# Key projection of a streaming-encoder layer: four blocks turned on TensorE and six taken in plain float32

## The chip, the cores and the metric

One Trainium2 chip, all 8 of its cores. Each core computes 256 of the 2048 tokens, with no communication: what it needs of earlier tokens it computes again. The metric is the device time of the slowest core, in microseconds, the median of the runs. Times inside a run are microseconds from the start of a core's span.

## The reference

One layer (D_MODEL 1024, SEQ 2048, float32). The branch that the change touches is the gated linear attention, whose state at a token sums over everything before it:

```
h = rms_norm(x, g_norm) * (1 + scale) + shift        # scale, shift from silu(c) @ ada_w
qa, ka, va, ga, qb, kb, vb, gb, za, zm = split(h @ w_in)
ya = sliding_window_attention(qa, ka, va, sinks) * silu(ga)
log_alpha = log_sigmoid(za @ w_alpha + b_alpha) / 16
# per chunk of 64 tokens: S_c = decay * S_(c-1) + sum_s (k_s * later decays) v_s^T ; o_t = q_t^T S_chunk(t)
yb = rms_norm(gla(qb, kb, vb, log_alpha), g_head) * silu(gb)
merged = sigmoid(zm_a) * (ya @ w_br_a) + sigmoid(zm_b) * (yb @ w_br_b)
out = rms_norm(x + gate * (merged @ w_out), final_g)
```

## The kernel before, in words

The sequence up to a core's last token is cut into 16 blocks of 128 tokens; a core with a shorter past gets zeros. Blocks are numbered in the order in which they are scanned: 0 is the one nearest to the core's own tokens, 13 the farthest, 14 and 15 are its own. For each block the kernel computes the keys `kb` and the low-rank logits `za` (272 columns together, called `kz`), from them the decay of each key, and then `outer`: the decayed keys times the raw rows of the block, summed over blocks 0 to 13 in four banks of PSUM. The value projection is applied once, to that sum.

A block is fetched twice. `x_cols[s]` holds it with channels on the partitions; it is the stationary operand of the key product (`keys`, line 551). `x_rows[s]` holds it with tokens on the partitions; it is what `outer` (line 637) multiplies and what ScalarE squares (`square`, line 1509) for the norms. The SyncE queue issues nearly all transfers in the order written from line 441 on: scale rows of `ada_w` (4 MB), the key weights, the first column blocks, shift rows (4 MB) and then the remaining blocks. `cols` and `rows` wait for the place in their ring.

Products run as three fp32r products (`three`, line 539): high times high, low times high, high times low. So ScalarE writes a high part (`cols_high`, `key_weights_high`), and VectorE the low part (`cols_low`, `key_weights_low`). A product goes over the 1024 channels in 8 chunks of 128. The weights are multiplied by the row `gscale` first; the shift is added at the end as one row, `kz_row`, which `key_shift` (line 583) computes in plain float32 from the shifts of `shift_of` (line 1015) on VectorE. `keys_read` (line 1113) multiplies a block's result by the norm of its tokens and adds `kz_row`.

The norms of blocks 0 and 1 come from the column blocks: ScalarE squares them (`cols_square`, line 1500) and TensorE sums over partitions (`column_sums`, line 576). Those of the others come from the rows.

The steps of a pair of blocks: `za_transpose`, `decay_logits`, on ScalarE and VectorE the logarithm and its parts (`log_terms`, `log_decay`, `log_decay_high`), `decay_sums` on TensorE, the exponential (`weights`), `weighted_keys`, and then `outer`. Every engine runs its instructions in the order written by hand; TensorE's start is written from line 890 on, VectorE's from line 1074, ScalarE's from line 1588. `spread_c`, at the very start, repeats c over the partitions for the dot products of `dot_c` (line 993).

## Time and profile before

| what | value |
|---|---|
| median of 3 runs | 345.01 us (343.83 to 345.53) |
| the profiled execution | 345.01 us, span of its slowest core (core 2) 343.1 us |
| spans of the eight cores | 342.4, 340.3, 343.1, 338.0, 339.5, 340.6, 340.7, 337.9 us |
| mean granted clock of TensorE, core 0 and core 2 | 0.978 and 0.952 |
| TensorE busy, VectorE busy, ScalarE busy (core 2) | 306.8, 220.7, 169.1 us |
| bytes moved by DMA on core 2 | 62.48 MB |

A row of the timeline gives the start, the duration, the engine, the source line, the operation, what it writes and reads, its shape and how many were merged (x8), and in brackets how long the engine had stood idle before and what ended that. The duration of merged rows runs from the first start to the last end; products overlap, so the next may start before the last has ended. A float32 product is issued as two instructions, a transpose or an fp32r product as one. PEclk is the granted clock of TensorE, 1.00 being full speed.

### The profile page before, as it was taken

The numbers are of one execution on the slowest core, as the hardware profiler recorded it, in microseconds if no ns is written. First come the engines' busy times: TensorE is split into PE (matmuls) and PEld (weight loads), VectorE is DVE, ScalarE is ACT, GpSimd is POOL, SyncE is SP. The second block draws the span as 40 slices with busy tenths as digits, with TensorE's granted clock in tenths as the row PEclk, the third lists the DMA queues.
The fourth block names the chain that finished last, engine by engine and source line by source line (L and its number), as shares of the span: only waits on it lengthen the run. The fifth ranks groups of instructions, "written<-read, shape, count | busy, mean of one in ns | idle before, by whom it ended". The sixth has DMA issues, their size and how long they took to land.

```text
span 343.1 us, 5170 instructions; the slowest of 8 cores (337.9 to 343.1 us)
## 1 busy us (share of the span) xinstructions
PE 306.8 (89%) x1990; PEld 258.7 (75%) x1990; DVE 220.7 (64%) x460; ACT 169.1 (49%) x317; POOL 27.0 (8%) x31
## 2 busy tenths in 40 slices
PE   4076979999989999999999899899999999799991
PEld 3075968676756666668997678788899999799791
DVE  2749976854597898954665865728665514655834
ACT  4316139956375564634534665425635625534412
POOL 0000000000000000000001011100000000556132
PEclk9555899999999999999999989999999999999998
DMA  7999999659775897000706520077062496375103
GB/s 211 327 320 318 323 342 334 217 158 299 221 228 168 213 308 274 2 1 3 232 19 241 143 104 0 2 246 235 13 241 70 188 285 230 154 246 182 63 2 122
DMA packets 17420, 62.48 MB, mean 182 GB/s; under 512 B 1986, under 2 KB 2676, under 8 KB 17140
## 3 DMA queue, kind: packets, MB, share of 16 engines
q1 hardware_dynamic: 16836, 60.78, 53.2%
q10 hardware_dynamic: 560, 1.38, 1.5%
q8 instruction: 16, 0.26, 0.3%
q14 instruction: 8, 0.07, 0.1%
HBM read 61.10 MB, written 1.05 MB: 181 GB/s over the span
## 4 chain that ended last, share of the span: by engine, by line
PE 63%; DVE 16%; DMA 7%; ACT 7%; issue 3%; POOL 2%; SPq 1%; POOLq 0%; DVEq 0%; ACTq 0%
PE bank L541 16%; PE bank L543 15%; PE bank L542 15%; PE bank L650 8%; DMA ada_scale<-in_ada_t 6%; DVE w_lo L1170 4%; DMA w_raw<-in_w_panels 2%; ACT w_hi L1538 1%; DVE ada_scale L995 1%; PE bank L633 1%; PE bank L587 1%; DVE gate_tiles L995 1%; DVE xt_lo L1039 1%; ACT squares L1514 1%; POOL m_lo L517 1%
## 5 line engine op out<-in xcount | busy, mean ns | idle before, releaser
L1170 DVE TENSOR_TENSOR w_lo<-w_raw,w_hi 128x1024 fp32r<-128x1024 f32 x52 | 63.1, 1243 | 42.3 <-ACT w_hi L1538 42.2
L1538 ACT ACTIVATE w_hi<-w_raw 128x1024 fp32r<-128x1024 f32 x52 | 53.2, 1052 | 7.8 <-DMA w_raw<-in_w_panels 7.6
L541 PE MATMUL bank<-h_hi,w_hi 128*128 128x256 f32 (+1 forms) x192 | 56.3, 293 | 0.1
L543 PE MATMUL bank<-h_hi,w_lo 128*128 128x256 f32 (+1 forms) x192 | 54.7, 285 | 0.0
L542 PE MATMUL bank<-h_lo,w_hi 128*128 128x256 f32 (+1 forms) x192 | 54.7, 285 | 0.0
L541 PEld LDWEIGHTS bank<-h_hi,w_hi 128*128 128x128 f32 x192 | 36.7, 191 | 1.1 <-issue 0.8
L542 PEld LDWEIGHTS bank<-h_lo,w_hi 128*128 128x128 f32 x192 | 36.7, 191 | 0.3 <-issue 0.2
L543 PEld LDWEIGHTS bank<-h_hi,w_lo 128*128 128x128 f32 x192 | 36.7, 191 | 0.0
L541 PE MATMUL bank<-wkz_hi,xt_hi 128*128 128x272 f32 x96 | 30.8, 321 | 4.1 <-DVE wkz_lo L1012 3.6
L543 PE MATMUL bank<-wkz_hi,xt_lo 128*128 128x272 f32 x96 | 29.8, 311 | 0.0
L542 PE MATMUL bank<-wkz_lo,xt_hi 128*128 128x272 f32 x96 | 29.8, 310 | 0.0
L650 PE MATMUL bank<-xr_raw,kd 128*128 128x512 f32 x64 | 28.9, 594 | 0.2
L541 PEld LDWEIGHTS bank<-wkz_hi,xt_hi 128*128 128x128 f32 x96 | 20.2, 211 | 5.4 <-DVE wkz_lo L1012 4.2
L506 POOL TENSOR_TENSOR gt_lo<-gt_plain,gt_hi 128x512 fp32r<-128x512 f32 x4 | 5.1, 1286 | 209.8 <-ACT gt_hi L1678 209.8
L650 PEld LDWEIGHTS bank<-xr_raw,kd 128*128 128x128 f32 x64 | 11.6, 190 | 12.2 <-issue 12.1
L542 PEld LDWEIGHTS bank<-wkz_lo,xt_hi 128*128 128x128 f32 x96 | 20.3, 212 | 0.0
L543 PEld LDWEIGHTS bank<-wkz_hi,xt_lo 128*128 128x128 f32 x96 | 20.2, 210 | 0.0
L541 PE MATMUL bank<-y_hi,w_hi 128*128 128x256 f32 x64 | 18.2, 285 | 1.9 <-DVE tmp L1368 1.9
L541 PE MATMUL bank<-w_hi,h_hi 128*128 128x512 f32 x48 | 19.6, 407 | 0.0
L543 PE MATMUL bank<-w_hi,h_lo 128*128 128x512 f32 x48 | 18.8, 391 | 0.0
L542 PE MATMUL bank<-w_lo,h_hi 128*128 128x512 f32 x48 | 18.7, 389 | 0.0
L542 PE MATMUL bank<-y_lo,w_hi 128*128 128x256 f32 x64 | 18.1, 283 | 0.0
(247 smaller groups left out, 671.6 us busy)
## 6 DMA issues: line engine op xcount, KB each, us to landing
w_raw<-in_w_panels SPq DMA_DIRECT2D x52, 512.0 KB, 6.3
xt_raw<-in_x_cols SPq DMA_DIRECT2D x12, 512.0 KB, 11.3
xr_raw<-in_x_rows SPq DMA_DIRECT2D x12, 512.0 KB, 9.0
gate_tiles<-in_ada_t SPq DMA_DIRECT2D x8, 512.0 KB, 7.5
ada_shift<-in_ada_t SPq DMA_DIRECT2D x3, 1024.0 KB, 18.2
ada_scale<-in_ada_t SPq DMA_DIRECT2D x2, 1024.0 KB, 14.9
xt_raw_more<-in_x_cols SPq DMA_DIRECT2D x4, 512.0 KB, 6.6
h_raw<-in_x_own SPq DMA_DIRECT2D x1, 1280.0 KB, 7.6
```

Source lines behind the costliest of these rows:

```text
L506: T(gt_lo[:, 2 * t:2 * t + 2], gt_plain[:, 2 * t:2 * t + 2], gt_hi[:, 2 * t:2 * t + 2].bitcast(F32), ALU.subtract).then_inc(gt_ready, 1)
L517: T(m_lo[:, n, :], tmp[:, b, :NT], m_hi[:, n, :].bitcast(F32), ALU.subtract).then_inc(m_ready, 1)
L541: mm(o, a_hi, b_hi, start=start, stop=False)
L542: mm(o, a_hi, b_lo, start=False, stop=False)
L543: return mm(o, a_lo, b_hi, start=False, stop=stop)
L587: last = mm(z[:, :KZ], shift[:, k:k + 1].to_broadcast([P, P]), wkz_raw[:, k, :], start=k == 0, stop=k == KB - 1)
L633: mm(c_acc[:], later_r[:], part, start=p == 0 and part is hi, stop=False, skip_group_check=True)
L650: last = mm(o, kd_of(p)[:, i, a], rows_of(s)[:, b], start=s == 0, stop=s == PREFIX - 1)
L995: V.scalar_tensor_tensor(tile, tile, 0.5, c_silu[:], ALU.mult, ALU.mult, accum_out=mod[:, at:at + 1]).then_inc(done, 1)
L1039: V.tensor_tensor(cols_low_of(s).rearrange("p k n -> p (k n)"), cols_raw_of(s), cols_high_of(s).rearrange("p k n -> p (k n)").bitcast(F32) ...
L1170: V.tensor_tensor(w_lo[:, r], w_raw[:, r], w_hi[:, r].bitcast(F32), ALU.subtract).then_inc(w_ready, 1)
L1538: A(w_hi[:, q % RING], w_raw[:, q % RING], ACT.Copy).then_inc(w_hi_ready, 1)
```

## The change

- Blocks 0 to 3 are no longer fetched as columns. Their rows are fetched where the columns were, and `turn` transposes them on TensorE into two banks of PSUM, from where ScalarE copies them into the column ring (`turned_cols`). `x_rows` of these blocks is then not fetched again later.
- Keys of blocks 0 to 5 are one plain float32 product of the unsplit block with `wkz_plain`, the scaled weights unsplit. The high and low parts of the weights are made from `wkz_plain` afterwards and used from block 6 on.
- `column_sums` and `cols_square` are gone; ScalarE squares the rows of blocks 0 to 3 too, and `rms_pair` of pairs 0, 1 and 2 replaces `rms_first` and the pairs that followed.
- ScalarE, not VectorE, writes the three masks, `half_g`, `all_r` and `kz_row`.
- Block 4's keys go to a third bank of the later sums. The order of TensorE, VectorE and ScalarE at the start is rewritten.

```diff
@@ queue of SyncE
-            cols(0)
+            rows(0)
             ada(ada_scale, 1, scale_loaded, 2)
             ada(ada_scale, 1, scale_loaded, 3)
             ada(ada_scale, 1, scale_loaded, 4)
-            cols(1)
+            rows(1)
             ada(ada_shift, 0, shift_loaded, 0)
-            cols(2)
+            rows(2)
...
-            cols(3)
+            rows(3)
             for i in range(2, len(ADA_TILES)):
                 ada(ada_shift, 0, shift_loaded, i)
-            cols(4)
-            cols(5)
-            for s in (2, 3, 4, 5, 0, 1):
+            for s in range(TURNED, PLAIN):
+                cols(s)
+            for s in range(TURNED, PLAIN):
                 rows(s)
@@ keys
+                    if s < PLAIN:
+                        last = mm(key_bank(s)[:, :KZ], cols_raw_of(s)[:, k * P:(k + 1) * P], wkz_plain[:, k, :], start=k == 0, stop=k == KB - 1)
+                    else:
+                        last = three(key_bank(s)[:, :KZ], cols_high_of(s)[:, k, :], cols_low_of(s)[:, k, :],
+                                     wkz_hi[:, k, :], wkz_lo[:, k, :], k == 0, k == KB - 1)
@@
-            def column_sums(s):
-
-                pe.wait_ge(cols_squared, s + 1)
+            def turn(s):
+
+                pe.wait_ge(*rows_landed(s))
+                if s:
+                    pe.wait_ge(plain_ready, s)
                 for k in range(KB):
-                    last = mm(c_acc[:, s:s + 1], xr_raw[:, 2 + s, k * P:(k + 1) * P], ones[:, 0:1], start=k == 0, stop=k == KB - 1)
-                last.then_inc(cols_summed, 1)
+                    last = nc.tensor.transpose(g_acc[2 + k // 4][:, (k % 4) * P:(k % 4 + 1) * P], rows_of(s)[:, k * P:(k + 1) * P], ident)
+                last.then_inc(turned, 1)
@@ order of TensorE
             spread_c()
-            column_sums(0)
-            keys(0)
-            keys(1)
-            column_sums(1)
-            keys(2)
+            turn(0)
+            keys(0, range(0, 4))
+            turn(1)
+            keys(0, range(4, KB))
+            keys(1, range(0, 4))
+            turn(2)
+            keys(1, range(4, KB))
+            keys(2, range(0, 4))
             key_shift(range(0, 4))
+            turn(3)
+            keys(2, range(4, KB))
             keys(3, range(0, 4))
             key_shift((4, 5))
-            keys(3, range(4, 7))
+            keys(3, range(4, KB))
             key_shift((6, 7))
-            keys(3, (7,))
+            keys(4, range(0, 4))
+            za_transpose(0)
+            keys(4, range(4, KB))
             pe.wait_ge(consts_loaded, 16 * CONSTS)
             pe.wait_ge(masks_ready, 1)
-            za_transpose(0)
             decay_logits(0)
-            keys(4)
-            keys(5, range(0, 4))
+            keys(5, range(0, 6))
             decay_sums(0)
-            keys(5, range(4, KB))
+            keys(5, range(6, KB))
@@ order of VectorE
-            cols_low(0)
             scale_of(2)
             scale_of(3)
-            key_weights_low(2)
-            key_weights_low(3)
             scale_of(4)
-            key_weights_low(4)
-            cols_low(1)
             shift_of(0)
-            cols_low(2)
+            for i in range(2, len(ADA_TILES)):
+                key_weights_low(i)
             dve.wait_ge(consts_loaded, 16 * CONSTS)
             dve.wait_ge(w_al_hi_ready, 1)
...
             shift_of(1)
-            cols_low(3)
-            for i in range(2, len(ADA_TILES)):
-                shift_of(i)
-            rms_first()
+            rms_pair(0)
+            shift_of(2)
+            shift_of(3)
+            shift_of(4)
+            rms_pair(1)
...
-            dve.wait_ge(kzrow_full, 1)
-            V.tensor_copy(kz_row[:], z[:, :KZ]).then_inc(kzrow_ready, 1)
             dve.wait_ge(kzrow_ready, 1)
-            keys_read(0)
-            keys_read(1)
-            cols_low(4)
+            for s in range(TURNED):
+                keys_read(s)
             low_rank(0)
-            cols_low(5)
             log_decay(0)
-            rms_pair(1)
-            keys_read(2)
-            keys_read(3)
+            rms_pair(2)
+            keys_read(4)
             weighted_keys(0)
@@ ScalarE
+            def turned_cols(s):
+
+                act.wait_ge(turned, s + 1)
+                if s == TURNED - 1:
+                    act.wait_ge(scale_summed, KB)
+                for half in range(2):
+                    last = A(cols_raw_of(s)[:, half * 512:(half + 1) * 512], g_acc[2 + half][:], ACT.Copy)
+                last.then_inc(plain_ready, 1)
...
+            key_weights(0)
+            key_weights(1)
+            square(0)
+            turned_cols(0)
             key_weights_high(0)
             key_weights_high(1)
...
+            key_weights(2)
+            key_weights(3)
+            turned_cols(1)
+            key_weights(4)
+            square(1)
+            for i in range(2, len(ADA_TILES)):
+                key_weights_high(i)
+            turned_cols(2)
             low_rank_weights()
...
+            square(2)
+            seed_pair(0)
+            masks()
+            square(3)
+            turned_cols(3)
+            seed_pair(1)
+            act.wait_ge(kzrow_full, 1)
+            A(kz_row[:], z[:, :KZ], ACT.Copy).then_inc(kzrow_ready, 1)
             low_rank_high(0)
-            square(2)
+            square(4)
             log_terms(0)
-            square(3)
+            square(5)
             log_decay_high(0)
```

`PLAIN` is 6 and `TURNED` is 4. `key_weights` writes `wkz_plain` (scaled by `gscale`), `key_weights_high` copies from it, `key_weights_low` subtracts the two.

## Rows read from the trace of the kernel before

**Rows 1.** The page, core 2: busy us, share of the span, instructions of each engine.

```profile
PE 306.8 (89%) x1990; PEld 258.7 (75%) x1990; DVE 220.7 (64%) x460; ACT 169.1 (49%) x317; POOL 27.0 (8%) x31
```

**Rows 2.** Waits of TensorE, whole span: us in total, times, longest.

```profile
PE bank L580 <- ACT xr_raw L1503: 11.5, 1, 11.5
PE bank L541 <- DVE wkz_lo L1012: 3.6, 2, 2.5
...
PE bank L541 <- DVE xt_lo L1039: 0.4, 1, 0.4
```

**Rows 3.** Windows, core 2: length; busy us (instructions) by engine; PEclk; DMA share, GB/s.

```profile
32.00:37.00 5.00, 4.91 (x22) 4.86 (x22) 4.83 (x14) 2.03 (x4) 0.00 (x0) 0.50 1.02 291
37.00:43.00 6.00, 6.00 (x48) 5.92 (x47) 5.82 (x10) 0.47 (x2) 0.00 (x0) 0.98 1.01 332
```

**Rows 4.** Second column block's issue; its and the third's size, us to landing.

```profile
4.66 0.74 SPq L416 DMA_DIRECT2D xt_raw<-in_x_cols  x1
...
xt_raw<-in_x_cols SPq DMA_DIRECT2D x1, 512.0 KB, 21.8
...
xt_raw<-in_x_cols SPq DMA_DIRECT2D x1, 512.0 KB, 24.8
```

**Rows 5.** Timeline of TensorE, core 2, 3 to 60 us.

```profile
3.53 3.46 PE L571 MATMUL bank<-tables,small 128*128 128x128 f32 x16 [3.53 <-DVE small L1082]
18.51 3.58 PE L580 MATMUL bank<-ones,xr_raw 128*128 128x1 f32 x16 [11.52 <-ACT xr_raw L1503]
...
39.24 0.37 PE L541 MATMUL bank<-wkz_hi,xt_hi 128*128 128x272 f32 x1
...
42.35 2.00 PE L587 MATMUL bank<-wkz_raw,small 128*128 128x272 f32 x8
...
50.57 0.38 PE L600 MATMUL bank<-tables,kz 128*16 128x128 f32 x2 [1.38 <-DVE kz L1115]
52.03 0.47 PE L609 MATMUL bank<-w_al,zaT 81*128 81x256 f32 x2 [1.08 <-DVE zaT L1119]
...
57.14 0.50 PE L633 MATMUL bank<-la_hi,later_r 128*128 128x512 f32 x1
...
59.99 3.67 PE L650 MATMUL bank<-xr_raw,kd 128*128 128x512 f32 x8
```

**Rows 6.** Timeline of TensorE, core 2: four transposes of 128x128.

```profile
179.82 0.60 PE L742 MATMUL bank<-tables,vT 128*128 128x128 f32 x4
```

**Rows 7.** Timeline of ScalarE, core 2.

```profile
5.61 0.60 ACT L1497 ACTIVATE c_silu<-bank 128x512 f32<-128x512 f32 x1 [2.43 <-PE bank L571]
...
31.73 0.83 ACT L1552 ACTIVATE w_al<-w_al_raw 17x256 fp32r<-17x256 f32 x2
32.57 0.42 ACT L1554 ACTIVATE w_al_hi<-w_al_raw 17x256 fp32r<-17x256 f32 x1
...
54.70 1.04 ACT L1514 ACTIVATE squares<-xr_raw 128x1024 f32<-128x1024 f32 x1
...
58.16 0.60 ACT L1583 ACTIVATE weight<-bank 128x512 f32<-128x512 f32 x1 [0.33 <-PE bank L634]
```

**Rows 8.** Window, core 0, columns as in rows 3.

```profile
18.00:28.00 10.00, 8.27 (x37) 8.06 (x37) 8.02 (x18) 4.86 (x8) 0.00 (x0) 1.00 0.97 320
```

**Rows 9.** Timeline of VectorE, core 2: first and last of `shift_of(1)`.

```profile
36.86 1.22 DVE L995 SCALAR_TENSOR_TENSOR ada_shift<-ada_shift,c_silu 128x1024 f32<-128x1024 f32 x1
...
39.34 0.16 DVE L1021 TENSOR_TENSOR small<-small,tables 128x2 f32<-128x2 f32 x1
```

**Rows 10.** Core 4: a wait of TensorE in 40 to 60 us, and windows.

```profile
PE bank L600 <- DVE kz L1115: 1.6, 1, 1.6
...
48.00:50.00 2.00, 1.76 (x8) 1.79 (x9) 1.32 (x2) 1.94 (x5) 0.00 (x0) 0.59 1.04 358
50.00:52.00 2.00, 2.00 (x12) 2.00 (x11) 0.69 (x1) 1.97 (x5) 0.00 (x0) 0.55 0.98 348
```

**Rows 11.** Timeline of TensorE, core 0: its first `outer`.

```profile
58.84 3.67 PE L650 MATMUL bank<-xr_raw,kd 128*128 128x512 f32 x8
```

More of the change, by code:

```diff
@@ L75 @@
 ORDER += [("out", n) for n in range(len(PIECES))]
-RMS_FIRST = 2
+TURNED = 4
+PLAIN = 6
 SQUARES_EARLY = 8
-SQUARE_ORDER = [*range(RMS_FIRST, SQUARES_EARLY), *range(PREFIX, BLOCKS), *range(SQUARES_EARLY, PREFIX)]
+SQUARE_ORDER = [*range(SQUARES_EARLY), *range(PREFIX, BLOCKS), *range(SQUARES_EARLY, PREFIX)]
 RMS_ORDER = [s // 2 for s in SQUARE_ORDER[::2]]
+KEY_READS = {5: 2, 6: 1, 7: 6}
 BLOCK_ORDER = [*range(PREFIX - 1, -1, -1), *range(BLOCKS - 1, PREFIX - 1, -1)]
@@ L150, in build @@
     own_rows = place("own_rows", [P, TB, D], at=h_at)
+    wkz_plain = place("wkz_plain", [P, KB, KZ], at=h_hi_at)
+    assert size_of([P, TB, D]) <= h_hi_at - h_at and size_of([P, KB, KZ]) <= size_of([P, KB, NTH])
+    early_squares = place("early_squares", [P, D], at=scan_at + 12 * D)
     put = packer(scan_at, scan_rows_at)
@@ L345, in key_bank @@
     def key_bank(s):
-        return g_acc[s - 2] if 2 <= s < KEY_LEAD else acc[s % 2]
+        return g_acc[s - 2] if 2 <= s <= TURNED else acc[s % 2]
     def la_of(p):
@@ L1070, in rms_pair @@
                 dve.wait_ge(xr_squared, 2 * order + 2)
-                rms(p, order + 2, ssq_x)
-                dve.wait_ge(rs_ready, order + 2)
+                rms(p, order + 1, ssq_x)
+                dve.wait_ge(rs_ready, order + 1)
             V.memset(ones[:], 1.0)
@@ L1174, in splits @@
                     w_low(q)
-            dve.wait_ge(kzrow_full, 1)
-            V.tensor_copy(kz_row[:], z[:, :KZ]).then_inc(kzrow_ready, 1)
             dve.wait_ge(kzrow_ready, 1)
-            keys_read(0)
-            keys_read(1)
-            cols_low(4)
+            for s in range(TURNED):
+                keys_read(s)
             low_rank(0)
-            cols_low(5)
             log_decay(0)
-            rms_pair(1)
-            keys_read(2)
-            keys_read(3)
+            rms_pair(2)
+            keys_read(4)
             weighted_keys(0)
-            rms_pair(2)
             low_rank(1)
-            keys_read(4)
             keys_read(5)
@@ L1513, in square @@
                     act.wait_ge(xr_squared, before)
-                A(squares[:], rows_of(s), ACT.Square, accum_out=ssq_x[:, s:s + 1]).then_inc(xr_squared, 1)
+                if s == TURNED:
+                    act.wait_ge(scale_summed, KB)
+                A((early_squares if s < TURNED else squares)[:], rows_of(s), ACT.Square, accum_out=ssq_x[:, s:s + 1]).then_inc(xr_squared, 1)
             def rms_seed(p, sums_of, n=2):
@@ L1544, in key_weights_high @@
                     act.wait_ge(gscale_ready, k + 1)
-                    A(wkz_hi[:, k, :], wkz_raw[:, k, :], ACT.Copy, scale=gscale[:, k:k + 1]).then_inc(wkz_hi_ready, 1)
+                    A(wkz_plain[:, k, :], wkz_raw[:, k, :], ACT.Copy, scale=gscale[:, k:k + 1]).then_inc(wkz_scaled, 1)
+            def key_weights_high(i):
+                for k in ADA_TILES[i]:
+                    act.wait_ge(wkz_scaled, k + 1)
+                    A(wkz_hi[:, k, :], wkz_plain[:, k, :], ACT.Copy).then_inc(wkz_hi_ready, 1)
             def low_rank_weights():
```

94 lines of the change are left out of this document (33 added, 61 removed).

## The prediction

> **What bounds the kernel now.** I read the busy shares first: TensorE has work for 89% of the span, and no other engine comes near it [rows 1]. The reader is to see next, in the waits of TensorE, that its idle time lies almost wholly ahead of block 1: 11.5 us until the first squares of a column block are there and 3.6 us for split key weights [rows 2]. The windows of the clock then show a second loss at the same place: in 32 to 37 us the granted clock is 0.50, which is 1.2 of 2.4 GHz, and in 37 to 43 us it is 0.98 [rows 3]. From the first `outer` at 59.99 us [rows 5] to the end of the 343.1 us span lie 283.1 us that this change leaves as they are but for the arrival of data. So all of the argument is: when does the first `outer` (block 0) start, and when do the keys of block 6 start behind it. The issue and landing of the next two column blocks [rows 4] and the TensorE timeline [rows 5] answer it. The execution with this span took 345.01 us, so 1.9 us lie outside it; 345.01 is also the median of the runs shown.
>
> **The start of TensorE.** `column_sums` goes and `turn` takes its place. A turn is 8 transposes of 128x128 float32, which no row of before shows on this data. Nearest are four transposes of the values, 0.60 us for x4 with 0.27 for the last one's own length: 0.11 us each, 0.9 us a turn at the full clock [rows 6]. That is the low bound and the value I take; the high one is a float32 product of 128 columns in two instructions, 0.216 us each at half clock (`spread_c`) [rows 5], so 1.7 us a turn at full clock. At half clock I take 1.7 us. Turn 0 runs as soon as rows(0) lands, at about 16.5, ScalarE copies both halves out (two of 0.60 us overlapping, 1.1 us [rows 7]), and keys 0 starts at 19.7 instead of behind the column sums, which end at 18.51 + 3.58 = 22.1 [rows 5].
>
> The plain key product is float32 with 272 columns, as `key_shift` is: 8 instructions for 4 chunks in 2.00 us with an own length of 0.39, so 0.23 an instruction and 0.455 us a chunk [rows 5]. A split block is 42.35 - 39.24 = 3.11 us, 0.39 a chunk [rows 5]. A plain block is 3.64 us, so six blocks cost TensorE 3.2 us more at full clock; four turns cost 3.5; the two column sums return half of 3.58 each, 3.6. TensorE thus has about 3 us more work, and it can win only by doing work in the 11.5 us it idled.
>
> How much of that it gets is set by rows(1). It takes the place of cols(1) in the queue of SP, is issued at 4.66 and lands 21.8 us later, at 26.5 [rows 4]; the bytes ahead of it are the same. rows(2), issued 1.3 us later, takes the place of cols(2) and its 24.8 us: 30.8 [rows 4]. Turn 0 and half of keys 0 are done by 23.3 even at half clock (19.7 + 4 x 0.91), then TensorE stands until 26.5. In other words 3.2 us of the new early work are bought and then lost to a transfer.
>
> From 26.5 on it is unbroken. Before, TensorE was busy 4.91 of 5 us from 32 on and the clock rose at 37, 5 us after [rows 3]; I take 4.5 us here, a rise at 31.0, with bounds 26.5 (core 0 kept 1.00 over 18 to 28 us [rows 8]) and 31.5. Turn 1 ends 28.2; 2.8 us at half clock are 3.1 chunks; the other 0.9 of keys 0 end at 31.4, half of keys 1 at 33.2, turn 2 (its rows are there) at 34.1.
>
> **The new wait for the shift.** Here is the step that I think decides. ScalarE does `low_rank_weights` only behind `turned_cols(2)`, and VectorE, in order, waits for it before `shift_of(1)`. So: 34.1, copies 1.1, low-rank weights 0.83 + 0.42 less overlap = 1.2 [rows 7], VectorE's subtraction for w_al about 0.4, as ScalarE's copy of the same operand, shift_of(1) from 36.86 to 39.50 in before, 2.64 us [rows 9]. That sums to 39.7 with handovers. TensorE has half of keys 1, half of keys 2 and shift chunks 0 and 1 meanwhile, 10 chunks = 4.55 us, and stands from 38.65 to 39.7: 1.05 us. Behind it on VectorE queue rms_pair(0), 1.2 us, and the shifts 4 to 7; they end about 46, ahead of their use.
>
> From 39.7 TensorE has 2 shift chunks, turn 3, halves of keys 2, 3, 3 and 4, four shift chunks, za_transpose, half of keys 4: 26 chunks x 0.455 + 0.9 + 0.3 = 13.0 us. `decay_logits(0)` starts at 52.7, where before had 52.03 [rows 5]. The 1.38 and 1.08 us waits ahead of it in before are gone, filled by keys 4; that is the gain of the change, and the work above has eaten it.
>
> **The new wait for the decay.** From decay_logits to decay_sums before needs 57.14 - 52.03 = 5.1 us: three functions, a square of 1.04 us and its readout in the way, the high part, the low part [rows 5, 7]. ScalarE has the same order in the new kernel. Before, 12 split chunks, 4.7 us, covered it; now six plain ones, 2.73 us, and the logits, 0.3. TensorE stands 2.0 us and sums start at 57.8. From there before needs 2.85 us to `outer` (the exponentials [rows 7], the weighted keys). Now VectorE has rms_pair(2) and keys_read(4) in that stretch too, about 1.6 us, but sums and exponentials (0.60) take as long, so both lie beside them; I take 2.7 us, half a microsecond of it idle on TensorE. `outer` starts at 60.5 against 59.99: +0.5.
>
> **What follows.** cols(6) and the rest reach SBUF about 6 us earlier, since four blocks of 512 KB are fetched once; the only wait this can remove is 0.4 us for xt_lo ahead of keys 6 [rows 2]. Net +0.1 us. VectorE loses six splits and the masks, ScalarE gains copies: neither is the last arrival at a wait other than those two, so I cost these at nothing; if the ScalarE work were uncovered it would be the mask copies, five of 128 columns and less, under the 0.42 of 256 [rows 7] each, at most 2 us together ahead of turned_cols(3), which has some 2 us to spare. The DMA that is freed costs and gives nothing behind 64 us, as TensorE has no wait on a transfer there.
>
> **The clock behind the new wait.** Core 4 shows what a stretch of waits costs. It waited 1.6 us for the same keys and a second time behind them, then had a granted clock of 0.59 and 0.55 over 48 to 52 us [rows 10]: (0.41 + 0.45) x 2 = 1.7 us of TensorE lost. Core 2 waited 1.38 and 1.08 us there [rows 5] and its clock did not fall. The new wait of 2.0 us is longer than any of these, though it stands nearly alone (0.5 us follow); I count a fall as likely on some cores and not on all. The time is that of the slowest of eight cores. Core 0 ended 342.4, 0.7 us ahead of core 2, though its `outer` came 1.15 us earlier, 58.84 [rows 11]: what follows takes it as long, and the new waits bring both to `outer` at nearly one time. If one of them takes the fall and the other does not, the end moves by 1.7 less a part of the distance between them; I take +1.2. Sum: 345.0 + 0.1 + 1.2 = 346.3.
>
> **Rivals.** (1) Forecast, the gain is eaten by the two waits and one fall of the clock: 346.3, own range 344.8 to 347.5, chance 0.45. (2) Slower: the turns do not hold the clock up as products do. For: the column sums of one column, 3.58 us long, did not raise it [rows 5]. Against: 8 transposes move 128 columns each. Place: turn 3 stands right behind the wait at 38.65, so wait and turn would be 2 us without products; price a second fall of 1.7 us, or a rise 1 to 2 us later at half that. It decides from a fall of the clock between 38 and 45 us. 346.3 + 1.7 = 348.0, chance 0.24. The Trainium skill, "TensorE: Matmul & The Clock Gate", "Part 4: PE-mode transpose", states that a transpose does not count as busy for the clock as a product does; by that rule this rival holds. No row of before shows transposes alone for long enough to tell. (3) Faster: the clock is already up when turn 1 starts, as core 0 held 1.00 over 18 to 28 us [rows 8]. Then turn 2 ends 1.3 to 1.7 us earlier, all that follows moves with it, and if no core falls: 343.4; with squares a little earlier out of the decay's way, 342.8. Chance 0.22. Against: core 2 was at 0.50 as late as 37 us [rows 3]. (4) Nothing changes: the waits come out under 1.6 us and no core's clock falls, 345.1. Chance 0.09.
>
> **How the numbers follow.** A measurement of this kernel tells 0.5%, 1.7 us, from no change: below 343.3 is faster, above 346.7 slower. Rival 3 gives faster 0.17 and same 0.05; the forecast same 0.29, slower 0.16; rival 2 slower 0.22, same 0.02; rival 4 same 0.09. Together 0.17, 0.45, 0.38. The range for 8 in 10 is 343.0 to 348.4: from within rival 3 to rival 2, with the high price of a turn (two on the path ahead of 34.1 and one behind, +0.8 each at full clock) partly inside. The forecast is 346.3.
>
> **What would show it.** Right: keys 0 starts near 19.7, TensorE idles about 3 us until rows(1); a wait of about 1 us in key_shift released by VectorE's shift; a wait of about 2 us of decay_sums on la_lo; no wait ahead of decay_logits; `outer` near 60.5; 0.455 us a plain chunk. Wrong: `outer` before 59, a turn of more than 1 us at full clock, w_al_hi not the last arrival of VectorE's wait near 36, or a fall of the clock on all cores or on none.

## The result and the profile after

The changed kernel takes 343.14 us in the median of 20 runs, the kernel before beside it 344.77 us (20 runs). The ratio is 0.996 with a 95% interval of 0.9942 to 0.9978: 1.4 us or 0.4% faster (the medians differ by 1.6 us), inside the 0.5% that the prediction called no change. The forecast was 346.3, 0.4% slower: the change moved the time the other way, and the interval does not reach 1. 343.14 lies at the lower end of the forecast's range. Some executions here have one die at a lower clock and are longer by over 10 us; no number below is from them, unless it says which cores it takes.

The profiled execution took 342.9 us, with the span of its slowest core, core 4, at 341.1 us. First the engines' busy times on the page, which answer to [rows 1]:

```profile
PE 307.4 (90%) x1942; PEld 254.3 (75%) x1942; DVE 211.5 (62%) x448; ACT 171.7 (50%) x335; POOL 28.5 (8%) x31
```

TensorE has as much to do as before. Its waits, core 4 of after (us in total, times, longest), which answer to [rows 2]:

```profile
PE bank L591 <- DMA xr_raw<-in_x_rows: 8.6, 2, 8.3
...
PE bank L598 <- DVE small L1034: 1.8, 1, 1.8
...
PE bank L642 <- DVE la_lo L1130: 1.5, 1, 1.5
...
PE bank L569 <- ACT xt_raw L1496: 1.2, 1, 1.2
PE bank L569 <- ACT wkz_plain L1539: 0.8, 1, 0.8
...
PE bank L659 <- issue: 0.5, 1, 0.5
```

Both waits that the prediction named are there (L598 is `key_shift`, L642 `decay_sums`), and the one for the low part of block 6 is gone. The timeline of TensorE on the same core, which answers to [rows 5]:

```profile
17.26 1.97 PE L591 MATMUL bank<-tables,xr_raw 128*128 128x128 f32 x8 [8.31 <-DMA xr_raw<-in_x_rows]
20.40 3.99 PE L569 MATMUL bank<-wkz_plain,xt_raw 128*128 128x272 f32 x8 [1.17 <-ACT xt_raw L1496]
24.64 1.82 PE L591 MATMUL bank<-tables,xr_raw 128*128 128x128 f32 x8 [0.25 <-DMA xr_raw<-in_x_rows]
...
31.07 1.04 PE L591 MATMUL bank<-tables,xr_raw 128*128 128x128 f32 x8
31.95 3.83 PE L569 MATMUL bank<-wkz_plain,xt_raw 128*128 128x272 f32 x16
35.62 1.08 PE L598 MATMUL bank<-wkz_raw,small 128*128 128x272 f32 x4
38.52 1.18 PE L598 MATMUL bank<-wkz_raw,small 128*128 128x272 f32 x4 [1.82 <-DVE small L1034]
39.53 1.04 PE L591 MATMUL bank<-tables,xr_raw 128*128 128x128 f32 x8
...
51.43 0.61 PE L620 MATMUL bank<-w_al,zaT 81*128 81x256 f32 x2
51.87 2.92 PE L569 MATMUL bank<-wkz_plain,xt_raw 128*128 128x272 f32 x12
56.33 0.50 PE L642 MATMUL bank<-la_hi,later_r 128*128 128x512 f32 x1 [1.54 <-DVE la_lo L1130]
...
58.95 3.67 PE L659 MATMUL bank<-xr_raw,kd 128*128 128x512 f32 x8 [0.51 <-issue]
...
62.69 0.29 PE L540 MATMUL bank<-wkz_hi,xt_hi 128*128 128x272 f32 x1
```

Turn 0 takes 1.97 us at half clock, turns 2 and 3 take 1.04 at full. Turn 1 starts at 24.64, when its rows land, not at 26.5. The windows of core 4 (columns as in [rows 3]) show where the clock rose and that it stayed up across both waits:

```profile
20.00:26.00 6.00, 5.35 (x15) 3.86 (x16) 5.16 (x11) 2.56 (x7) 0.00 (x0) 0.50 0.98 324
26.00:35.00 9.00, 8.19 (x41) 6.55 (x40) 6.18 (x18) 7.14 (x16) 0.00 (x0) 0.99 0.98 328
35.00:42.00 7.00, 5.18 (x27) 4.09 (x26) 5.17 (x14) 4.33 (x15) 0.00 (x0) 1.00 1.00 342
42.00:56.00 14.00, 12.79 (x58) 10.22 (x56) 7.60 (x22) 6.28 (x15) 0.00 (x0) 1.00 0.87 273
56.00:62.00 6.00, 5.16 (x17) 2.91 (x18) 5.57 (x16) 4.40 (x7) 0.00 (x0) 1.00 0.88 305
```

One core does not explain the time of the slowest of eight. Start of the first `outer` and of keys 6 on each core, from the eight timelines:

| | first `outer`, cores 0 to 7 | mean | keys 6, mean and latest |
|---|---|---|---|
| before | 58.84 57.41 59.99 58.51 57.13 58.30 58.26 56.97 | 58.18 | 62.55, 64.29 |
| after | 58.41 57.61 57.63 58.26 58.95 58.34 58.96 58.50 | 58.33 | 62.08, 62.70 |

In the mean `outer` is 0.15 us later; keys 6 follows 3.74 us behind it where before had 4.3 to 4.5, so it is 0.47 earlier. The eight cores now lie within 1.35 us of each other where they lay within 3.0, and the latest keys 6 is 1.6 us earlier. Their granted clocks differ in the same place. Before, the clock rose behind the column sums between 27.3 and 37.3 us on the seven cores whose records reach back that far, was at 0.5 again on three (0, 3, 7) between 30.5 and 35, and on three (0, 1, 4) between 48.3 and 54.6, behind the waits of 1.6 and 1.1 us ahead of `za_transpose` and `decay_logits`. Core 0 of before had both falls:

```profile
30.70:34.00 3.30, 3.30 (x17) 3.30 (x16) 3.02 (x7) 1.49 (x4) 0.00 (x0) 0.50 1.00 340
...
51.20:54.50 3.30, 3.30 (x16) 3.30 (x16) 0.87 (x2) 3.21 (x7) 0.00 (x0) 0.50 1.01 319
```

After, it rose between 24 and 29.5 us on the six cores with such a record and fell on none before 195. One such fall costs 1.7 us: what is missing from 1.00, summed over windows of 1 us. The spread that is left has another source: cores 4 and 6, the latest to `outer` in after, waited 1.8 us in `key_shift` where five others waited 0.92.

### The profile page after: what moved, and what is told of

Same layout as the page of the kernel before. It is cut to its first block, busy times and chain, and to the rows that moved or that the text cites. A ratio compares the mean times of both kernels' runs of the same rounds, so it can differ in the third digit from the quotient of the medians.

```text
span 341.1 us, 5078 instructions; the slowest of 8 cores (337.2 to 341.1 us)
## 1 busy us (share of the span) xinstructions
PE 307.4 (90%) x1942; PEld 254.3 (75%) x1942; DVE 211.5 (62%) x448; ACT 171.7 (50%) x335; POOL 28.5 (8%) x31
## 3 DMA queue, kind: packets, MB, share of 16 engines
HBM read 59.00 MB, written 1.05 MB: 176 GB/s over the span
## 4 chain that ended last, share of the span: by engine, by line
PE 64%; DVE 13%; DMA 7%; ACT 5%; SPq 4%; issue 3%; POOL 2%; POOLq 0%; DVEq 0%; ACTq 0%
PE bank L540 14%; PE bank L542 14%; PE bank L541 14%; PE bank L659 9%; DMA ada_shift<-in_ada_t 6%; DVE w_lo L1167 3%; PE bank L569 3%; SPq L424 2%; DMA w_raw<-in_w_panels 2%; ACT w_hi L1532 1%; POOL m_lo L516 1%; PE bank L642 1%; SPq L451 1%; DVE gate_tiles L1009 1%; SPq L412 1%
## 5 line engine op out<-in xcount | busy, mean ns | idle before, releaser
L569 PE MATMUL bank<-wkz_plain,xt_raw 128*128 128x272 f32 x80 | 21.9, 423 | 2.0 <-ACT xt_raw L1496 1.2
L569 PEld LDWEIGHTS bank<-wkz_plain,xt_raw 128*128 128x128 f32 x80 | 15.6, 204 | 6.0 <-ACT xt_raw L1496 1.6
L542 PE MATMUL bank<-y_hi,w_lo 128*128 128x256 f32 x64 | 18.1, 283 | 0.0
L540 PE MATMUL bank<-wkz_hi,xt_hi 128*128 128x272 f32 x56 | 16.3, 290 | 0.0
L542 PE MATMUL bank<-wkz_hi,xt_lo 128*128 128x272 f32 x56 | 16.2, 289 | 0.0
L541 PE MATMUL bank<-wkz_lo,xt_hi 128*128 128x272 f32 x56 | 16.1, 288 | 0.0
```

Source lines behind the costliest of these rows:

```text
L540: mm(o, a_hi, b_hi, start=start, stop=False)
L541: mm(o, a_hi, b_lo, start=False, stop=False)
L542: return mm(o, a_lo, b_hi, start=False, stop=stop)
L569: last = mm(key_bank(s)[:, :KZ], cols_raw_of(s)[:, k * P:(k + 1) * P], wkz_plain[:, k, :], start=k == 0, stop=k == KB - 1)
```

## The experiments

Spans in the table are means over the compared executions: that of all eight cores, and that of the slowest core. Kernels of one group shared a chip and the runs of before.

| kernel | runs | eight cores | slowest | ratio to before, 95% |
|---|---|---|---|---|
| before (first group) | 6 | 340.4 | 343.5 | |
| after_again | 8 | 339.2 | 341.4 | 0.9957 (0.9925 to 0.9989) |
| after_lowrank | 9 | 338.3 | 340.9 | 0.9948 (0.9910 to 0.9985) |
| before_busy | 7 | 340.3 | 343.0 | 0.9983 (0.9921 to 1.0045) |
| before (second group) | 10 | 341.1 | 344.0 | |
| after_decay | 11 | 338.6 | 341.1 | 0.9920 (0.9878 to 0.9963) |
| after_both | 5 | 338.0 | 340.3 | 0.9889 (0.9840 to 0.9938) |
| after_wait3 | 7 | 341.7 | 344.2 | 1.0009 (0.9976 to 1.0042) |
| before_wide | 10 | 340.1 | 342.4 | 0.9943 (0.9915 to 0.9972) |
| before (third group) | 9 | 341.3 | 344.1 | |
| both_again | 6 | 338.6 | 340.4 | 0.9886 (0.9858 to 0.9913) |
| masks_vector | 6 | 340.0 | 342.2 | 0.9937 (0.9909 to 0.9965) |
| before_turns | 4 | 341.5 | 344.4 | 1.0012 (0.9975 to 1.0049) |

**after_again: is the gain luck?** The changed kernel, no edit.

> The changed kernel itself, for the other runs to stand beside on one chip. Its first profile has the first outer at 57.6 to 59.0 us over the cores (before: 57.0 to 60.0) and the keys of block 6 at 61.4 to 62.7 (before 61.3 to 64.3). Theory C (clock and spread): the clock of TensorE rises at 24 to 29.5 us and falls on no core before 180 us, so every profile shows keys 6 below 63 and the ratio to before is 0.994 to 0.998. Rival L (luck of one profile): the profile of before had an unusually late core; then this one shows keys 6 up to 64 and a ratio of 0.998 to 1.003.

The same ratio, first `outer` at 58.12 in the mean (57.49 to 59.04), latest keys 6 at 62.79, and no fall of the clock between its rise and 194 us on any core. The table splits the gain: 1.2 us over all cores, and 0.8 us more on the slowest, whose distance to the mean shrinks from 3.1 to 2.2. The second part leans on one execution of before at 348.54 us, one of six. Over the 25 executions of before in the three groups the distance is 2.9 us, over 27 of the changed kernel, those of the first measurement among them, 2.3: 0.6 us. So about two thirds of the gain are in the mean of the cores and one third in their spread.

**plain_only and plain_again: the plain products alone.** The kernel before with keys 0 to 5 as one plain product; column fetches, `cols_square` and `column_sums` stay.

```diff
+                    if s < PLAIN:
+                        last = mm(key_bank(s)[:, :KZ], cols_raw_of(s)[:, k * P:(k + 1) * P], wkz_plain[:, k, :], start=k == 0, stop=k == KB - 1)
+                    else:
                         last = three(...)
```

> Before with one part of the change: the keys of blocks 0 to 5 as plain float32 products of the unsplit column blocks and unsplit scaled weights, blocks fetched as before, column sums kept, masks on VectorE. Theory P (the splits were the cost): the waits for split weights and blocks (3.6 us, 0.5 us) and the wait ahead of decay_logits shrink, TensorE pays 3.2 us more for six plain blocks, and the ratio to before is 0.996 to 0.999, as good as the whole change. Rival T (the turned blocks are what starts TensorE early and so lifts its clock): the column sums keep the clock at half until 28 us or later, plain products cost 0.5 us a block more, and the ratio is 1.000 to 1.006.

> The kernel of plain_only once more: the kernel before with keys 0 to 5 as plain float32 products, blocks 0 to 3 still fetched twice and summed by columns. Theory P (the plain products alone would have given the gain, since they take the splits off VectorE): ratio to the kernel before 0.993 to 0.997, as the whole change. Theory T (without the turns TensorE still does the one-column sums, its clock falls between 42 and 52 us on several cores, and the 0.455 us a chunk instead of 0.39 is not paid back): spans of 339 to 343, ratio 1.000 to 1.006.

No ratio is taken for these two; I compare the single cores at over 0.94 of mean clock. In the group of plain_again their mean span is 341.12 us (36 spans) against 341.15 (118) for before; in that of plain_only 339.9 (30) against 340.1 (180). Each of the two differences is known to about 0.4 us, so the plain products alone do not give the 1.2 us of the mean. What they do to the slowest of eight, these single cores can't tell. Waits of TensorE, plain_again, core 1, 14 to 64 us:

```profile
PE bank L592 <- ACT xr_raw L1505: 10.3, 1, 10.3
PE bank L612 <- DVE kz L1119: 1.4, 1, 1.4
PE bank L599 <- DVE small L1032: 1.0, 1, 1.0
PE bank L621 <- DVE zaT L1123: 1.0, 1, 1.0
```

TensorE still idles 10.3 us ahead of the column sums (L592), the pair of waits of 1.4 and 1.0 us ahead of `za_transpose` and `decay_logits` is back, and behind it the clock fell at 50 us on two of cores 0 to 5. In the profile of plain_only, cores 0 to 3, 6 and 7, the wait in `key_shift` is 1.6 to 2.5 us. Behind it the clock fell on three of the six (waits of 1.86, 2.36 and 2.48 us), and on two more at 49 us, behind the pair. Core 2 of plain_only:

```profile
41.78 1.57 PE L599 MATMUL bank<-wkz_raw,small 128*128 128x272 f32 x4 [1.86 <-DVE small L1032]
...
42.50:45.80 3.30, 3.30 (x9) 2.41 (x8) 2.73 (x12) 0.00 (x0) 0.00 (x0) 0.50 0.98 346
```

Theory T had foreseen falls between 42 and 52 us on several cores; its ratio was not measured.

**before_busy, before_turns, before_wide: is it the clock?** All three are the kernel before with TensorE kept at work in its early idle time. before_busy puts 40 float32 products of 128 columns behind `spread_c`, before_turns 80 transposes there; before_wide has the 40 products, column sums 128 columns wide, and 5 and 4 products ahead of `za_transpose(0)` and `decay_logits(0)`.

```diff
             spread_c()
+            for i in range(40):
+                mm(z[:, 0:P], ones[:], ident, start=True, stop=True)    # before_turns: 80 times nc.tensor.transpose(z[:, 0:P], ones[:], ident)
...
-                    last = mm(c_acc[:, s:s + 1], xr_raw[:, 2 + s, k * P:(k + 1) * P], ones[:, 0:1], start=k == 0, stop=k == KB - 1)
+                    last = mm(c_acc[:, s:s + P], xr_raw[:, 2 + s, k * P:(k + 1) * P], ones[:], start=k == 0, stop=k == KB - 1)
```

(The second hunk and the 5 and 4 products are in before_wide alone.)

> Before with 40 extra float32 products of 128 columns into an unused bank between spread_c and the first column sums, results not read: they fill TensorE's idle 7 to 18.5 us. Theory C (what the change gains is the clock): the clock rises before 14 us and stays, column sums take 1.8 us instead of 3.58, keys 0 to 3 run at full speed, the first outer comes 1.5 to 3 us earlier, ratio 0.991 to 0.996. Rival W (the waits for scale rows and shift rows set the time, whatever the clock): the first outer moves by less than 0.7 us, ratio 0.998 to 1.001.

> As before_busy (the kernel before with filler behind spread_c), but the filler is 80 float32 transposes of 128x128, of 0.11 us each at full clock and 0.21 at half, 8.8 to 17 us in all, into an accumulator that is free then. If transposes raise the clock, it is up on all or most cores by 12 to 16 us and the later fillers take 0.11 us each; the first column sums follow at the full clock. If they don't (the Trainium skill, TensorE: Matmul & The Clock Gate, Part 4: PE-mode transpose), all 80 take 0.21 us, 17 us in all, and the clock stays at 0.5 until products have followed, past 24 us. My forecast: they raise it, as the changed kernel's clock rose at 24 to 29.5 us among turns.

> The kernel before with TensorE kept at work in its early waits and no other change: 40 filler float32 products of 128 columns behind spread_c, the column sums made as products of 128 columns (a matrix of ones for the one column), and 5 and 4 filler products ahead of za_transpose(0) and decay_logits(0), all into accumulators that are free then. Theory C (the kernel before is slow on its slowest core because the clock there rises late or falls again, and the change's gain is that it does neither): the clock is up from 12 to 20 us and falls on no core before 60 us; the eight first outer products lie within 1.5 us instead of 3.0; the latest keys 6 is at or below 62.7 (before 64.3), ratio 0.991 to 0.997. Theory W (the waits for the rows of scale and shift and the split of the key weights set these times whatever the clock): spread and latest keys 6 as before (3 us, 64.3), ratio 0.999 to 1.001 or slower by the fillers that reach past a wait.

Do transposes hold the clock? Windows of core 1 of before (the idle engine), then a row and a window of core 1 of before_turns; the window holds transposes and nothing else:

```profile
8.00:12.00 4.00, 0.00 (x0) 0.00 (x0) 3.38 (x7) 1.71 (x2) 0.00 (x0) 0.91 1.03 352
12.00:16.00 4.00, 0.00 (x0) 0.00 (x0) 2.14 (x7) 0.68 (x2) 0.00 (x0) 0.50 0.94 305
```

```profile
8.23 9.04 PE L893 MATMUL bank<-tables,ones 128*128 128x128 f32 x80
...
12.00:16.00 4.00, 4.00 (x39) 4.00 (x38) 2.75 (x7) 0.16 (x1) 0.00 (x0) 1.00 0.98 296
```

80 transposes in 9.04 us are 0.11 us each, at a granted clock of 1.00, where the idle core fell to 0.50 at 11 us. The 80 take 8.9 to 10.1 us on the eight cores, and once up, the clock stayed up through them on every one. It rose at 7.6 to 10.4 us, on three cores (2, 4 and 6) 1.2 to 2.5 us after the transposes had begun. Whether they or the products of `spread_c` ahead of them raised it, this run does not show.

What happens at the column sums? In before_busy the clock was down again by 21.7 us on seven of eight cores (all but core 3; the profile's cores 4 to 7 show only the levels 0.50 and 1.00 before 53 us). The idle time ahead of the sums was only 0.8 us on core 1, 0.6 on core 7 and 0.2 on core 4. In before_turns, with 2.0 to 3.1 us of idle time there, it was down by 22.6 on all eight. In before_wide, with the same 40 products ahead, 1.5 to 3.4 us of idle time and sums of 128 columns, it was still up at 25 us on six of eight. Core 1 of before_busy, then core 5 of before_wide:

```profile
19.00:21.00 2.00, 1.68 (x14) 1.68 (x14) 1.62 (x2) 0.27 (x1) 0.00 (x0) 0.91 1.06 344
21.00:22.00 1.00, 1.00 (x6) 1.00 (x6) 1.00 (x3) 0.00 (x0) 0.00 (x0) 0.50 0.94 205
```

```profile
19.00:21.00 2.00, 1.16 (x10) 1.17 (x11) 1.11 (x1) 0.78 (x1) 0.00 (x0) 1.00 1.03 342
21.00:22.00 1.00, 1.00 (x11) 1.00 (x11) 1.00 (x2) 0.00 (x0) 0.00 (x0) 1.00 0.98 311
```

before_wide lost the clock later all the same, at 25.6 to 30.7 us behind its waits of up to 3.3 us for `wkz_lo`, and had it back by 36; "falls on no core before 60" was wrong. From 36 us to 190 it did not fall on any. Its first `outer` products lie within 1.7 us of each other (57.08 to 58.76; expected 1.5) and the latest keys 6 is at 63.05 (expected 62.7, before 64.29). It gains 1.0 us in the mean span and 1.6 on the slowest core without any of the change's parts: a steadier clock alone is worth about as much as the change (1.2 and 2.1 in the first group). before_busy and before_turns, whose clock was lost at the sums and which keep the pair of waits, show no gain. For before_busy the interval still allows the change's.

The pair of waits can be followed through all profiles. Where it stands, the clock fell behind it on 3 of 8 cores of before, 3 of 8 of before_turns, one of cores 0 to 3 of before_busy, and the cores of the plain kernels named above. In the seven profiles without it and without a wait of over 2.6 us (after, after_again, after_lowrank, after_decay, after_both, both_again, masks_vector: 56 cores) the clock fell on no core between its rise and 190 us.

**after_lowrank: what does key_shift wait for?** `low_rank_weights` ahead of `turned_cols(2)` on ScalarE.

```diff
-            turned_cols(2)
             low_rank_weights()
+            turned_cols(2)
```

> The changed kernel with ScalarE's low-rank weights ahead of the third turned copy instead of behind it. The prediction held that VectorE waits for these weights before the second shift and so makes TensorE wait in key_shift (0.9 to 1.8 us in the profile). Theory as predicted: the wait in key_shift shrinks by 0.9 us or more and the time by 0.2%. Rival D (the shift rows land last: VectorE stood 0.93 us for the transfer behind the low-rank weights): the wait in key_shift shrinks by 0.5 us at most on most cores and the time is that of the changed kernel within 0.1%.

The wait ahead of the second part of `key_shift` is gone or at 0.2 to 0.4 us on seven cores and 1.59 us on core 5. On cores 0, 3 and 7 a wait of 0.4 to 1.5 us stands ahead of it instead, for block 2's columns, which ScalarE now copies later. VectorE's timeline shows the two cases, core 4 of after and core 5 of after_lowrank:

```profile
34.47 0.42 DVE L1102 TENSOR_TENSOR w_al<-w_al_raw,w_al_hi 17x256 fp32r<-17x256 f32 x1 [2.46 <-ACT w_al_hi L1554]
35.81 1.23 DVE L1009 SCALAR_TENSOR_TENSOR ada_shift<-ada_shift,c_silu 128x1024 f32<-128x1024 f32 x1 [0.93 <-DMA ada_shift<-in_ada_t]
```

```profile
31.87 0.42 DVE L1102 TENSOR_TENSOR w_al<-w_al_raw,w_al_hi 17x256 fp32r<-17x256 f32 x1 [0.70 <-ACT w_al_hi L1554]
34.89 1.23 DVE L1009 SCALAR_TENSOR_TENSOR ada_shift<-ada_shift,c_silu 128x1024 f32<-128x1024 f32 x1 [2.61 <-DMA ada_shift<-in_ada_t]
```

Both are in the way: first `w_al_hi`, as predicted, and right behind it the shift rows' transfer, which the prediction did not have. On five cores of the changed kernel the wait is 0.92 us, set by `w_al_hi` alone; where it is longer the transfer was late too. First `outer` comes at 57.72 in the mean, 0.4 us ahead of after_again. The ratios of the two, 0.9948 and 0.9957, are not told apart by their intervals of 0.3% and more, so the expected 0.2% of time is neither shown nor excluded.

**after_decay and after_wait3: the wait for the decay.** The first gives the wait more cover: `za_transpose(0)` comes two chunks earlier, and `decay_logits(0)` has three chunks of keys 4 and six of keys 5 behind it (the text below says five and six). The second has none of these moves: it takes three chunks of cover away from the changed kernel (the comment in the diff has it).

```diff
-            keys(3, range(4, KB))
+            keys(3, range(4, 6))
             key_shift((6, 7))
-            keys(4, range(0, 4))
+            keys(3, range(6, KB))
+            keys(4, range(0, 2))
             za_transpose(0)
-            keys(4, range(4, KB))
+            keys(4, range(2, 5))
...
             decay_logits(0)
+            keys(4, range(5, KB))
             keys(5, range(0, 6))      # after_wait3 alone: range(0, 3), and range(3, KB) behind decay_sums
             decay_sums(0)
```

> The changed kernel with TensorE's order around the decay chain moved: za_transpose(0), decay_logits(0) and decay_sums(0) are issued two to three chunks of key products earlier or with more of them behind, so that five chunks of keys 4 and six of keys 5 lie between decay_logits and decay_sums (before: six of keys 5 alone). No work is added or left out. Theory A (the 1.54 us wait for la_lo ahead of decay_sums is a real cost that three more chunks of cover take away): decay_logits starts about 1.2 us earlier (50.2 instead of 51.4), the wait is 0.6 us or less, the first outer product comes 0.8 to 1.2 us earlier on every core, the latest keys 6 at 61.7 to 62.0 instead of 62.7, and the ratio to the kernel before is 0.991 to 0.994. Theory B (the chain from decay_logits over the decay to the first outer product sets the time, and the chain itself starts when its inputs are ready): a wait of 1 us or more shows up ahead of za_transpose or decay_logits instead, the outer products stay at 58 to 59, ratio 0.996.

> The changed kernel with three chunks of keys 5 moved from ahead of decay_sums to behind it: nothing is added or left out, the wait for la_lo grows by their 3 x 0.455 = 1.4 us to about 2.9 us. Theory C (one wait of this length makes the clock fall, which at 1.5 us it did not): the granted clock falls to 0.5 behind the wait on most cores, the first outer product comes earlier by the three chunks (it no longer stands behind them) but each product after it takes twice its time until the clock is back, keys 6 starts 1.4 + 1 to 2 us later than 62.1, latest 65 or more, ratio to the kernel before 1.002 to 1.006. Theory D (a single wait costs only itself, the falls of the kernel before had another cause, as several waits near each other or the column sums): the clock stays at 1.0, keys 6 is 1.4 us later (63.5), ratio 0.999 to 1.001.

after_decay, core 4:

```profile
37.51 1.18 PE L598 MATMUL bank<-wkz_raw,small 128*128 128x272 f32 x4 [0.92 <-DVE small L1036]
...
49.15 0.51 PE L620 MATMUL bank<-w_al,zaT 81*128 81x256 f32 x2
49.50 4.29 PE L569 MATMUL bank<-wkz_plain,xt_raw 128*128 128x272 f32 x18
54.21 0.50 PE L642 MATMUL bank<-la_hi,later_r 128*128 128x512 f32 x1 [0.42 <-DVE la_lo L1132]
...
56.83 3.67 PE L659 MATMUL bank<-xr_raw,kd 128*128 128x512 f32 x8 [0.52 <-issue]
```

The wait falls from 1.54 to 0.43 us on every core. From the start of `key_shift` to `outer` the cores with a 0.92 us wait in it take 21.32 us against 22.43: 1.11 us, all of it a gain in this stretch, as Theory A had it. The first `outer` of this profile is all the same no earlier than in after_again, 58.08 against 58.12 in the mean, since the clock rose only at 30 to 32 us on cores 1, 2 and 5 and the shift wait was 2.0 and 2.5 us on cores 3 and 7. The latest keys 6 is 63.47 instead of the expected 62. The gain stands in the times: a ratio of 0.992.

after_wait3, core 0, the wait in TensorE's timeline and the window behind it; then the same window on core 2, which waited just as long:

```profile
55.57 0.80 PE L642 MATMUL bank<-la_hi,later_r 128*128 128x512 f32 x1 [2.92 <-DVE la_lo L1130]
...
55.00:59.00 4.00, 3.43 (x10) 2.81 (x11) 2.79 (x10) 1.75 (x3) 0.00 (x0) 0.57 0.70 217
```

```profile
55.00:59.00 4.00, 3.98 (x18) 3.10 (x19) 2.30 (x10) 1.64 (x4) 0.00 (x0) 1.00 0.70 230
```

The clock fell behind the 2.92 us wait on two of eight cores (0 and 6), and on core 1 behind its 1.91 us wait of `key_shift`, at 39.5. So neither theory held whole: a single wait costs itself (keys 6 is 1.7 us later in the mean than in after, 1.4 of it the wait), and on some cores a fall. With eight cores and the slowest counting, "some" is enough: the slowest core is 0.2 us behind that of its before, the changed kernel's 2.1 us ahead.

**masks_vector: the masks and the key row back on VectorE.**

```diff
 (VectorE, behind w_al)
+            V.tensor_copy(later_r[:], later)
+            V.tensor_copy(upto_r[:], upto)
+            V.tensor_copy(suffix_r[:], suffix)
+            V.tensor_scalar(half_g, half_g, 0.5, None, ALU.mult)
+            V.tensor_scalar(all_r[:], ones[:], 1.0 / 16.0, None, ALU.mult).then_inc(masks_ready, 1)
```

> The changed kernel with one part undone: the five masks and the key row are copied by VectorE again, where the kernel before had them. VectorE gets 5 + 1 short copies of 0.1 to 0.4 us each, ScalarE loses them. Theory off-path (as predicted: these copies lie beside other work): first outer products at 58.1 to 58.4 in the mean, ratio to the kernel before 0.995 to 0.997, no difference to the change. Theory on-path: VectorE's small rows are what key_shift waits for (0.9 to 1.8 us), so 0.3 to 1 us of copies ahead of them makes that wait longer by as much: mean outer 58.7 to 59.3, ratio 0.998 to 1.000.

On core 4 VectorE now starts the five copies at 34.63 and shift 1 at 35.23, and TensorE stands for it:

```profile
35.10 0.22 DVE L1107 TENSOR_SCALAR all_r<-ones 128x128 fp32r<-128x128 f32 x1
35.23 1.22 DVE L1009 SCALAR_TENSOR_TENSOR ada_shift<-ada_shift,c_silu 128x1024 f32<-128x1024 f32 x1
...
37.93 1.18 PE L598 MATMUL bank<-wkz_raw,small 128*128 128x272 f32 x4 [1.52 <-DVE small L1034]
```

The wait is 1.52 us on seven cores instead of 0.92, `key_shift` to `outer` 23.05 us instead of 22.43, first `outer` at 59.13 in the mean: the 0.6 us of copies lie on the path. Its ratio of 0.9937 is not worse than the change's in the other groups, which the interval of 0.3% does not tell apart; the trace shows the step, the times do not.

**after_both and both_again: the two reorders together.** The edits are those of after_decay and after_lowrank; what moves in the second is ScalarE's `low_rank_weights`, not VectorE's as the text below has it.

> The order of after_decay, and VectorE's low_rank_weights ahead of turned_cols(2) as in after_lowrank. Theory A: the two gains add, about 0.4 us from the key_shift wait (mean first outer product 57.7 against 58.1 in the two runs that there are) and 0.8 to 1.2 us from the decay_sums wait: mean first outer product 56.6 to 57.0, ratio to the kernel before 0.988 to 0.993. Theory B (what one wait gives is taken by the next, since the small rows of scale and shift land when they land): mean outer 57.5 or later, ratio 0.994 to 0.996.

> The kernel of after_both once more, on a chip where the changed kernel's variants run beside it: mean first outer product 56.6 to 57.7, ratio to the kernel before 0.988 to 0.994 if its gain over the change (0.9957 and 0.996 in two measurements) is real; 0.995 to 0.997 if the 0.989 of the first run was made by few undisturbed runs.

0.9889 and 0.9886: on two chips the slowest core is 3.7 us ahead of before, where the change alone has 2.1. First `outer` comes at 57.50 and 57.29 in the mean; core 2 of both_again waits, between 21 and 62 us, for nothing longer than 0.8 us. This version is 1.1% faster than before, in two groups. The changed kernel did not run beside it; by the ratios, 0.989 against 0.996, it is ahead of that by 0.7%. Neither theory held whole for after_both: its mean `outer` of 57.50 is where B had it, its ratio where A had it. Some of the gain thus lies behind `outer` or in other executions than the profiled one.

## Why the prediction missed

**Right, with the measured value.** A plain chunk is 0.457 us (1.83 from 40.41 to 42.24 for four; 0.455). A turn takes 1.04 us at full clock and 1.97 at half (0.9 and 1.7, both some 14% low). Keys 0 starts at 20.4 (19.7). The wait of `key_shift` comes from VectorE's shift behind `w_al_hi` and is 0.92 us on five cores (1.05); on cores 4 and 6, with 1.8 us, the shift rows' landing at 35.8 us came last. No wait stands ahead of `decay_logits`. From the second part of `key_shift` to `decay_logits` 12.9 us pass (13.0), from there to `decay_sums` 4.9 (5.1), to `outer` 2.6 (2.7). The wait for `la_lo` is 1.54 (2.0). The wait of keys 6 is gone: `outer` to keys 6 is 3.74 us, 0.55 less than on core 2 before (0.4).

**The first step that failed: "rows(1) ... lands 21.8 us later, at 26.5", and with it "a rise at 31.0".** Turn 1 started at 24.0 to 25.5 us on the eight cores. The 26.5 was the landing on core 2, the latest of eight before. The clock rose on core 4 at 26, with the rows there and no 3 us gap ahead. That sets turn 2's end at 32.1 instead of 34.1 and the second part of `key_shift` at 38.5 instead of 39.7. That is 1.2 us; the stretches behind it are 0.1, 0.2 and 0.1 us shorter than in the sum, so `outer` is at 58.95 and not 60.5, 1.5 us.

**The second: "I take +1.2" for a fall behind the new wait.** No core of two profiles fell behind 1.54 us, and none behind a `key_shift` wait of up to 1.82. The mechanism exists. Single waits of 1.86 to 2.52 us ahead of 62 us, in plain_only, after_wait3 and after_decay, were followed by a fall on four of nine cores, those of 2.92 us on two of eight. The prediction had charged it to a wait of 2.0 us that came out at 1.54. Together 1.5 + 1.2 is 2.7 of the 3.2 us between 346.3 and 343.14; the other half us lies behind `outer`, where core 4 took 282.15 us to the end of its span and the sum had 283.1 - 0.4.

**The signs of being wrong.** All four that the prediction named came. `outer` was before 59 us on every core (57.61 to 58.96), a turn took 1.04 us at full clock, `w_al_hi` was not the last arrival on two cores, and the clock fell on no core behind the new waits.

**Which rival came nearest.** Rival 3, at 343.4: turn 2 earlier by about 2 us and no core's clock falling. But not by its condition or its evidence. The clock was not up when turn 1 started on core 4 (0.50 at 24.64 us, risen at 26.2); on cores 3 and 6 it was, by 0.5 and 1.0 us. The 1.00 of [rows 8] is core 0 ahead of its first clock record, at about 27 us. Its column sums, from TensorE's timeline of before, core 0, 19 to 24 us:

```profile
19.43 3.57 PE L580 MATMUL bank<-ones,xr_raw 128*128 128x1 f32 x16 [10.61 <-ACT xr_raw L1503]
```

That is the half-clock pace of core 2's 3.58 us [rows 5]; at the full clock the same 16 took 1.95 us in before_turns and before_busy. A granted clock should be held against the duration of an instruction whose full-clock time is known.

The fall that Rival 2 foresaw is refuted by before_turns and by turn 3, which stands behind a wait of up to 1.82 us and brought no fall. The Trainium skill, "TensorE: Matmul & The Clock Gate", "Part 4: PE-mode transpose", says that a transpose does not count as busy for the clock as a product does. The traces disagree for float32 transposes: in before_turns the granted clock was 1.00 over 8 us that held nothing else.

**What the sum left out.** It followed core 2, the slowest of one execution, and asked what moves its `outer`. The mean of the eight hardly moved there (+0.15 us). What moved is the spread, and the stretch from `outer` to the end, by 1.4 us in the mean: 0.6 of it up to keys 6, 0.8 behind. The kernel before drew a late rise (cores 2, 5 and 6) or a fall of the clock on every core, a fall at 1.7 us each, and the slowest core is one that drew badly. The parts of the change that touch this are the turns: they end the one-column sums, and the new order lets keys 4 fill the two waits of 1.4 to 1.6 and 1.1 us behind which three cores fell. plain_again, with the plain products but without the turns, still has both and shows no gain in the mean. "I cost these at nothing" for the masks was wrong by 0.6 us, as masks_vector shows, since VectorE is the last arrival at the `key_shift` wait that the prediction had just named.

**What stays open.** The mean spans of the profiles of before and after differ by 1.3 us, 0.5 of it ahead of keys 6 and 0.8 behind. Behind it, one core fewer falls near 197 us, where both kernels wait 1.7 us (seven and six of eight cores fall, 0.2 us in the mean), and the waits near 288 us for the output weights are 1.0 us a core before and 0.5 and 0.7 in the two profiles of the changed kernel. Over all profiles that wait is 0.5 to 1.0 us a core in the eight of the changed kernel and its variants, and 1.0 to 1.8 in the six of kernels that fetch four blocks twice (cores at over 0.94 of mean clock). So the 2.1 MB that are no longer fetched may be the cause, which no run here separates. That the turns alone, with split keys, would give the gain was not tried.

## What to carry to other kernels

Where the slowest of several cores is the metric, read the step in question on all cores before making the sum: the landing, the clock's rise and its falls have a spread, and an edit that narrows it gains beyond what it moves in the mean, here 0.6 us beyond 1.2. In this stage two waits of 1 to 1.6 us close together cost some cores the clock where a single one of 1.54 us did on none of 32, so a cover that splits or fills them pays twice. It is no rule for other stages: near 197 us, behind products of 64x64 blocks instead of 128x128, a single wait of 1.7 us cost it on seven of eight cores before and six of eight after. A wait that an edit creates is also the price list for everything ahead of its releaser: here 0.6 us of mask copies, 1.1 us of cover and 0.4 us of order were all to be had at the two new waits.

## What the hardware showed that was not expected

- The width of the column sums changed what the clock did behind them. With one column it was at 0.50 by 22.6 us on 15 of 16 cores (before_turns and before_busy), on one of them behind an idle time of 0.2 us; with 128 columns on two of eight (before_wide), though the 16 instructions take nearly as long (1.95 and 2.05 us at full clock).
- Whether a wait costs the clock is chance in part. Behind 1.4 to 1.5 and 1.1 us it fell on one of 12 cores (before, before_turns, and cores 0 to 3 of before_busy), behind 1.6 and 1.1 us on six of eight, and in the plain kernels, behind 1.3 to 1.5 and 1.0 us, on four of 12. A single wait of 1.54 us cost it on none of 32 cores of the changed kernel, after_lowrank and masks_vector; one of 1.86 to 2.52 us on four of nine (plain_only, after_wait3, after_decay), and one of 2.92 us on two of eight.
